# Moving an encoder block's first sums to GpSimd, with four buffers for its input and the rope tables later

## The chip, the cores and the metric

One Trainium2 chip, 8 cores. Each core runs the same program on one of the 8 batch rows; nothing is exchanged between cores. The metric is the device time of the slowest core, in microseconds (us).

## What is computed

The reference is one encoder layer. Only its beginning is touched by the change:

```python
h = rms_norm(x, g_mix)
proj = h @ w_in
c_q, c_kv, k_rope, dq, dk, dv = jnp.split(proj, split_pts, axis=-1)
q = rms_norm(c_q, g_q_lat) @ w_uq          # 8 MLA heads
kv = rms_norm(c_kv, g_kv_lat) @ w_ukv
k_rope = apply_rope(k_rope, cos_r, sin_r)
dq, dk = apply_rope(dq, cos_d, sin_d), apply_rope(dk, cos_d, sin_d)
lam = exp(sum(lambda_q1 * lambda_k1)) - exp(sum(lambda_q2 * lambda_k2)) + lambda_init
```

After it come the two attentions, an output projection, a cross attention into 256 memory tokens, a SwiGLU network and a last RMSNorm. Per core x is 2048 tokens by 2048 features, float32.

## The kernel before

The program is a row of stages; each writes its results to DRAM scratch tensors that the next one reads. The order on every engine is written out by hand, with semaphores between the engines. The change touches the first stage alone (`pool_s1`, `sp_s1`, `act_s1`, `dve_s1`, `pe_s1`).

**Tiles.** x arrives transposed, features on partitions. A token block `tb` has 512 tokens, and its 2048 features come as four tiles `g` of 128 x 2048 float32 (1 MB), so there are 16 tiles `a = 4*tb + g`. They pass through two buffers, `xs_t[a % 2]`. For each tile VectorE (DVE) multiplies by the gain into bfloat16 `hT` (L462, four instructions, semaphore `h_done`), ScalarE (ACT) squares the float32 tile (L352 for the first tile of a block, straight into `acc4`; L355 in place for the other three; semaphore `x_sq`), and DVE adds the squared tile to `acc4` (L468, `x_add`). After the fourth tile DVE folds `acc4` from 2048 to 1024 to 512 columns (L471, L474) into `accr`; the semaphore is `x_fold`. The squares of a block's first tile wait for the fold of the block before, which frees `acc4`.

**The first projection ("latent" part).** TensorE (PE) runs, for each of the four token blocks, seven groups `ch` of 16 matmuls (L637) over `hT`: groups 0 to 3 are c_q, 4 and 5 c_kv, 6 the rope key. w_in comes in pieces `w` of 0.5 MB into a ring of 7 (`NW`); GpSimd (POOL) issues them and the DMA casts float32 to bfloat16. In block 0 group `ch` waits for piece `ch`. After group 3 PE sums `accr` over partitions (L645, waits `x_fold`), DVE makes `epsx` of it (L533), ACT takes Ln and Exp (L395, L397, semaphore `x_r`). Ahead of group 5 PE waits for `x_r`, for four tiny matmuls (L628). Ahead of group 6 it sums the squares of c_q (L141). DVE turns those into a mean (`lat_mean`, L517), ACT into a reciprocal root (L383, L385), and DVE normalizes c_q out of PSUM (`lat_norm(0)`, L523), which frees the banks for the next block's group 0. The rope key is copied by ACT (L410) and swapped by PE (`kr_swap`, L610) right behind group 0 of the next block; the swap needs the bank that `lat_mean(1)` reads, so it waits for that instruction on DVE, in whose queue the block's last x tile, its sums and folds stand first.

**Rope tables.** `pos` is broadcast to 128 partitions, cast (L496), and twice five DVE instructions (L478 to L482) make the angles; ACT takes the sines (L359, L360). The first table set stands ahead of x tiles 0 and 1, the second between tiles 1 and 2. lambda is computed at the very start, from four small broadcasts.

**The stage's second part.** Past block 3 PE waits for the weights `wuq` and `wukv` (`ld_wl`). They lie over `xs_t` and `acc4`, so POOL issues them only after `x_fold` has reached 4 (L148), and w_in piece 7 behind them in the same queue. From there on PE runs 64 more groups of 16 matmuls with the smaller ones between.

Of the kernel before, what the change touches and what calls it, by code (L numbers as in the profile page):

```python
# [65 lines left out]
def build_program():  # L66
# [45 lines left out]
    with es:  # L112
# [59 lines left out]
        xs_t = [AR.f32(4, 512) for _ in range(2)]  # L172
# [17 lines left out]
        lamb = accr.rearrange("p (a b) -> p a b", a=4)  # L190
# [25 lines left out]
        ld_xs = [sem("ld_xs0"), sem("ld_xs1")]  # L216
# [41 lines left out]

        def pool_s1(e):
# [23 lines left out]
        def sp_s1(e):  # L283
            e.dma_start(out=cols[:], in_=cols_d).then_inc(ld_const, 16)
            e.dma_start(out=cf[:], in_=cf_d).then_inc(ld_const, 16)
            for i in range(4):
                e.dma_start(out=lamb[:, i, :], in_=lam_d[i:i + 1, :].partition_broadcast(128)).then_inc(ld_const, 16)
            e.dma_start(out=posi, in_=pos.partition_broadcast(128)).then_inc(ld_pos, 16)
            for a in range(16):
                if a >= 2:  # L290
                    if (a - 2) % 4 == 0:
                        e.wait_ge(x_sq, a - 1)
                        e.wait_ge(h_done, a - 1)
                    else:
                        e.wait_ge(x_add, 3 * ((a - 2) // 4) + (a - 2) % 4)
                e.dma_start(out=xs_t[a % 2], in_=xT[a // 4, a % 4].rearrange("p (c t) -> p c t", c=4)).then_inc(ld_xs[a % 2], 16)
                if a >= 8 and a % 4 == 1:
                    store_kr(e, a // 4 - 2)
# [39 lines left out]
        def act_s1(e, own):  # L338
# [6 lines left out]
            def square(a):  # L345

                tb, g = a // 4, a % 4
                if g == 0:
                    e.wait_ge(ld_xs[a % 2], 16 * (a // 2 + 1))
                    if tb:  # L350
                        e.wait_ge(x_fold, tb)
                    e.activation(out=acc4.rearrange("p (c t) -> p c t", c=4), in_=xs_t[a % 2], func=AF.Square).then_inc(x_sq, 1)  # L352
                else:
                    e.wait_ge(h_done, a + 1)
                    e.activation(out=xs_t[a % 2], in_=xs_t[a % 2], func=AF.Square).then_inc(x_sq, 1)  # L355
# [6 lines left out]
            e.wait_ge(lam_ready, 2)  # L362
            e.activation(out=sm[:, 5:6], in_=sm[:, 5:6], func=AF.Exp).then_inc(lam_exp, 1)
            e.activation(out=sm[:, 6:7], in_=sm[:, 6:7], func=AF.Exp).then_inc(lam_exp, 1)
            table(0, cosd, sind)
            square(0)
            square(1)
            table(1, cosm, sinm)
            square(2)
            square(3)  # L370
            eps6 = sm[:, EPS6:EPS6 + 1]
            for tb in range(4):
# [31 lines left out]
                lat_root(0)  # L404
                if tb < 3:
# [44 lines left out]
        def dve_s1(e, own):  # L450
# [4 lines left out]
            def x_tile(a):  # L455

                tb, g = a // 4, a % 4
                xt = xs_t[a % 2]
                e.wait_ge(ld_xs[a % 2], 16 * (a // 2 + 1))
                for j in range(4):  # L460
                    c = 4 * g + j
                    i = e.tensor_scalar(out=hT[:, c, tb * 512:(tb + 1) * 512], in0=xt[:, j, :], scalar1=cols[:, C_GMIX + c:C_GMIX + c + 1],  # L462
                                        scalar2=None, op0=ALU.mult)
# [25 lines left out]
            e.wait_ge(ld_const, 96)  # L489
            own.done(e.tensor_tensor(out=lamb[:, 0, :], in0=lamb[:, 0, :], in1=lamb[:, 1, :], op=ALU.mult))  # L490
            own.done(e.tensor_tensor(out=lamb[:, 2, :], in0=lamb[:, 2, :], in1=lamb[:, 3, :], op=ALU.mult))
            own.settle()
            e.reduce_sum(out=sm[:, 5:6], in_=lamb[:, 0, :], axis=AX.X).then_inc(lam_ready, 1)
            e.reduce_sum(out=sm[:, 6:7], in_=lamb[:, 2, :], axis=AX.X).then_inc(lam_ready, 1)
# [1454 lines left out]
```

## Time and profile before

| | us |
|---|---|
| median of 3 runs | 4178.08 |
| lowest and highest of them | 3795.83, 4327.57 |
| the profiled execution's own time | 3797.26 |
| its span (slowest core, core 0) | 3795.6 |
| PE busy in the span | 3525.1 (93%) |
| DVE, ACT, POOL busy | 943.6, 1041.3, 294.4 |

The span runs from the first to the last instruction of the slowest core. PE is busy 93% of it; the second line of the page's slices shows where it is not, above all in the first two of forty slices (95 us each). Times in the rows below are counted from the span's start.

### The profile page before, as it was taken

What the parts mean: (1) busy time and instruction counts of PE and PEld (TensorE: products, weight loads), DVE (VectorE), ACT (ScalarE), POOL (GpSimd) and SP (SyncE); (2) the same over time, 40 slices, a digit from 0 to 9 for tenths busy, and PEclk for the clock granted to TensorE, in tenths of its full rate; (3) what the DMA queues carried; (4) which work ended last, traced back from release to release, by engine and by line L of the source; (5) the groups of instructions that cost most, each with busy time, mean ns of one, the idle gap of its engine ahead of it and who ended that gap; (6) DMA issues with size and microseconds to landing.
All of it is one profiled execution on the core that took longest, in us unless ns stands there. A gap on an engine that the chain in (4) does not pass through costs nothing.

```text
span 3795.6 us, 50426 instructions; the slowest of 8 cores (3775.8 to 3795.6 us)
## 1 busy us (share of the span) xinstructions
PE 3525.1 (93%) x19090; PEld 1756.8 (46%) x19090; DVE 943.6 (25%) x1886; ACT 1041.3 (27%) x1307; POOL 294.4 (8%) x466
## 2 busy tenths in 40 slices
PE   3799998699999997888789999999999999999997
PEld 1344444577755554333334444444444444444443
DVE  4637510343311112333641001100112111110013
ACT  3332222577777762112430000000001000000001
POOL 0000000000000000000440000000000000000000
PEclk8899998899999998899999999999999999999999
DMA  6353434311122218878654344447655645446643
GB/s 154 92 122 89 90 93 118 87 46 47 35 58 57 64 49 188 191 160 221 181 171 86 70 79 77 71 94 158 133 100 137 126 92 102 90 92 143 124 86 109
DMA packets 164859, 406.24 MB, mean 107 GB/s; under 512 B 62352, under 2 KB 79760, under 8 KB 151568
## 3 DMA queue, kind: packets, MB, share of 16 engines
q0 software_dynamic: 57120, 191.00, 29.9%
q1 hardware_dynamic: 107504, 212.02, 17.3%
q8 instruction: 159, 2.61, 0.3%
q14 instruction: 76, 0.62, 0.1%
HBM read 499.30 MB, written 94.63 MB: 156 GB/s over the span
## 4 chain that ended last, share of the span: by engine, by line
PE 84%; DMA 8%; DVE 3%; issue 2%; ACT 1%; SPq 1%; POOL 0%; DVEq 0%; ACTq 0%; POOLq 0%
PE psA L141 39%; PE psA L1692 8%; PE psB L1692 8%; PE psB L986 6%; PE psB L141 5%; DMA s_x<-arena 5%; PE psB L992 4%; PE psA L967 3%; PE psA L966 3%; PE psA L707 3%; PE psA L958 3%; PE psA L637 1%; DMA arena<-s_mix 1%; PE psB L637 1%; SPq L926 1%
## 5 line engine op out<-in xcount | busy, mean ns | idle before, releaser
L141 PE MATMUL psA<-arena 128*128 128x512 bf16 (+1 forms) x6828 | 1484.2, 378 | 4.9 <-DVE arena L1810 3.4
L141 PEld LDWEIGHTS psA<-arena 128*128 128x128 bf16 x6828 | 668.6, 98 | 806.8 <-issue 10.7
L1019 ACT ACTIVATE arena<-psA 128x1024 bf16<-128x1024 f32 x512 | 523.4, 1023 | 232.9 <-PE psA L958 135.4
L141 PE MATMUL psB<-arena 128*128 128x512 bf16 (+1 forms) x1812 | 429.7, 391 | 60.3 <-DVE arena L1497 21.1
L1733 ACT ACTIVATE arena<-psA 128x512 bf16<-128x512 f32 x176 | 105.1, 597 | 1083.5 <-PE psA L141 1083.5
L820 POOL DMA_DIRECT2D arena<-w_st x328 | 173.5, 535 | 2779.8 <-PE psB L141 1146.5
L1766 DVE TENSOR_TENSOR arena<-psA,arena 128x512 bf16<-128x512 f32 x176 | 121.8, 692 | 1059.8 <-PE psA L141 1053.8
L141 PEld LDWEIGHTS psB<-arena 128*128 128x128 bf16 x1812 | 180.1, 101 | 292.9 <-issue 109.5
L1692 PE MATMUL psA<-arena 128*128 128x512 bf16 x1408 | 312.5, 379 | 2.7 <-DVE arena L1766 2.7
L1692 PE MATMUL psB<-arena 128*128 128x512 bf16 x1408 | 312.5, 379 | 0.0
L986 PE MATMUL psB<-arena 128*128 128x257 bf16 x2048 | 273.1, 276 | 39.7 <-DVEq L1043 27.0
L986 PEld LDWEIGHTS psB<-arena 128*128 128x128 bf16 x2048 | 185.9, 98 | 106.1 <-issue 72.6
L1692 PEld LDWEIGHTS psA<-arena 128*128 128x128 bf16 x1408 | 137.6, 98 | 169.6 <-issue 4.2
L1692 PEld LDWEIGHTS psB<-arena 128*128 128x128 bf16 x1408 | 137.8, 98 | 166.1
L1752 ACT ACTIVATE arena<-arena 128x512 f32<-128x512 f32 x64 | 40.3, 630 | 575.1 <-DVE arena L1810 575.1
L967 PE MATMUL psA<-arena 128*128 128x512 bf16 x512 | 194.0, 379 | 0.0
L966 PE MATMUL psA<-arena 128*128 128x512 bf16 x512 | 194.0, 379 | 0.0
L958 PE MATMUL psA<-arena 128*128 128x256 bf16 x1024 | 156.6, 277 | 12.9 <-DMA arena<-s_qkd 12.9
L992 PEld LDWEIGHTS psB<-arena 128*128 128x128 bf16 x2048 | 119.9, 96 | 100.0 <-issue 99.4
L992 PE MATMUL psB<-arena 128*128 128x129 bf16 x2048 | 157.0, 218 | 1.8 <-ACT arena L1019 1.1
L1810 DVE TENSOR_TENSOR arena<-psA,arena 128x512 f32<-128x512 f32 x32 | 22.0, 687 | 519.0 <-PE psA L1692 519.0
L637 PE MATMUL psA<-arena 128*128 128x512 bf16 x256 | 68.0, 431 | 64.1 <-DVE arena L462 59.3
(160 smaller groups left out, 1964.0 us busy)
## 6 DMA issues: line engine op xcount, KB each, us to landing
arena<-w_st POOLq DMA_DIRECT2D x328, 512.0 KB, 8.8
arena<-s_x SPq DMA_DIRECT2D x40, 1024.0 KB, 12.2
s_x<-arena SPq DMA_DIRECT2D x24, 1024.0 KB, 9.0
arena<-xT SPq DMA_DIRECT2D x16, 1024.0 KB, 4.9
arena<-xT SPq DMA_DIRECT2D x32, 512.0 KB, 6.2
s_x<-arena SPq DMA_DIRECT2D x32, 512.0 KB, 9.3
yT<-arena SPq DMA_DIRECT2D x16, 1024.0 KB, 4.2
arena<-w_in POOLq DMA_DIRECT2D x62, 256.0 KB, 6.4
```

What stands on the lines that cost most here:

```text
L141: last = e.matmul(out=out, lhsT=lhs(c), rhs=rhs(c), start=c == 0, stop=c == n - 1)
L637: m = e.matmul(out=bank(ch), lhsT=wcol(ch)[:, c, :], rhs=hT[:, c, tsl], start=c == 0, stop=c == 15)
L707: m = e.matmul(out=bank(i % 3), lhsT=hT[:, c, t * 128:(t + 1) * 128], rhs=wval(w + c // 4)[:, c % 4, :], start=c == 0, stop=c == 15)
L820: e.dma_start(out=ring[q % NR][:, c0:c0 + 2048], in_=w_st[stream[q]][:, c0:c0 + 2048]).then_inc(ld_ring[q % NR], 16)
L958: i = e.matmul(out=psA[:, c0 + j * 256:c0 + (j + 1) * 256], lhsT=k_[:, si, kt * 128:(kt + 1) * 128], rhs=q_[:, si, qi * 256:(qi + 1) * 256 ...
L966: e.matmul(out=b, lhsT=k_[:, 0, ksl], rhs=q_[:, 0, qsl], start=True, stop=False)
L967: i = e.matmul(out=b, lhsT=krz[h % 2][:, ksl], rhs=q_[:, 1, qsl], start=False, stop=True)
L986: i = e.matmul(out=o_bank(u, qc), lhsT=P[:, j * 256 + qc * 128:j * 256 + (qc + 1) * 128], rhs=vb[ji % 2][:, kt, 0:257], start=kt == 0, sto ...
L992: i = e.matmul(out=o_bank(u, qc), lhsT=P[:, j * 512 + qc * 128:j * 512 + (qc + 1) * 128], rhs=vb[ji % 2][:, kt, 128:257], start=kt == 0 an ...
L1019: e.activation(out=PT[g % 3], in_=psA[:, b0 * 512:(b0 + 2) * 512], func=AF.Exp, scale=scale).then_inc(p_done, 1)
L1692: m = e.matmul(out=d_bank(dc, tbp), lhsT=wd_view(blk)[:, f - f0, dc * 128:(dc + 1) * 128], rhs=actT[:, f, tbp * 512:(tbp + 1) * 512], star ...
L1766: e.tensor_tensor(out=actT[:, f, tk * 512:(tk + 1) * 512], in0=bank(2 * (k % 2) + 1), in1=sgb[k % 2], op=ALU.mult).then_inc(act_done, 1)
```

## The change

Six things are changed, all in the first stage.

1. The adds and folds of the squares go from DVE to POOL (`x_sums`). POOL runs them after issuing w_in pieces 0 to 6, block by block, and the loads of `wuq`, `wukv` and piece 7 on stand behind the fourth block's sums, as before.
2. x's tiles 0 to 11 use four buffers instead of two; the third and fourth lie in the part of `hT` that belongs to block 3, as eight pieces of 1 KB per partition each. Tiles 12 to 15 use the first two.
3. SyncE issues x tiles 0 to 2 right behind `cols`, then `cf` and `pos`, then tiles 3 to 5, then the four lambda broadcasts.
4. `cb` is issued behind piece 0 and is waited for at group 6 only.
5. Angles and sines come behind x tiles 0 to 3 on DVE and ACT (mla table first); lambda is computed in blocks 1 and 2.
6. On ACT the squares of the next block's first two tiles stand behind `lat_square(1)` and `lat_square(3)` instead of ahead of all of them.

```diff
-        xs_t = [AR.f32(4, 512) for _ in range(2)]
+        xs_t = [AR.f32(2048) for _ in range(2)]
...
+        xs_t = [v.rearrange("p (c t) -> p c t", c=8) for v in xs_t] + [hT[:, 8 * k:8 * k + 8, 1536:2048].bitcast(F32) for k in range(2)]
+        def xs_buf(a):
+            return a % 4 if a < 12 else a % 2
...
+        def x_sums(e, tb):
+            for g in range(1, 4):
+                a = 4 * tb + g
+                e.wait_ge(x_sq, a + 1)
+                if g > 1:
+                    e.wait_ge(x_add, 3 * tb + g - 1)
+                sums = acc4.rearrange("p (c t) -> p c t", c=8)
+                e.tensor_tensor(out=sums, in0=sums, in1=xs(a), op=ALU.add).then_inc(x_add, 1)
+            e.wait_ge(x_add, 3 * tb + 3)
+            e.tensor_tensor(out=acc4[:, 0:1024], in0=acc4[:, 0:1024], in1=acc4[:, 1024:2048], op=ALU.add).then_inc(pool_own, 1)
+            e.wait_ge(pool_own, tb + 1)
+            if tb:
+                e.wait_ge(col_mm, tb)
+            e.tensor_tensor(out=accr, in0=acc4[:, 0:512], in1=acc4[:, 512:1024], op=ALU.add).then_inc(x_fold, 1)
...
-            for w in range(4):
+            load(0)
+            e.dma_start(out=cb[:], in_=cb_d).then_inc(ld_cb, 16)
+            for w in range(1, 7):
                 load(w)
-            e.dma_start(out=cb[:], in_=cb_d).then_inc(ld_cb, 16)
-            for w in range(4, 7):
-                load(w)
+            for tb in range(4):
+                x_sums(e, tb)
             e.wait_ge(x_fold, 4)
...
-            e.wait_ge(lam_ready, 2)
-            e.activation(out=sm[:, 5:6], in_=sm[:, 5:6], func=AF.Exp).then_inc(lam_exp, 1)
-            e.activation(out=sm[:, 6:7], in_=sm[:, 6:7], func=AF.Exp).then_inc(lam_exp, 1)
-            table(0, cosd, sind)
-            square(0)
-            square(1)
-            table(1, cosm, sinm)
-            square(2)
-            square(3)
+            for a_ in range(4):
+                square(a_)
+            table(0, cosm, sinm)
+            table(1, cosd, sind)
...
-                if tb < 3:
-                    square(4 * tb + 4)
-                    square(4 * tb + 5)
                 for ch in range(4):
                     lat_square(ch)
+                    if tb < 3 and ch in (1, 3):
+                        square(4 * tb + 4 + ch // 2)
...
-                if g:
-                    e.wait_ge(x_sq, a + 1)
-                    e.wait_ge(x_add, 3 * tb + g - 1)
-                    e.tensor_tensor(out=acc4, in0=acc4, in1=xt.rearrange("p c t -> p (c t)"), op=ALU.add).then_inc(x_add, 1)
-                if g == 3:
-                    e.wait_ge(x_add, 3 * tb + 3)
-                    step(e.tensor_tensor(out=acc4[:, 0:1024], in0=acc4[:, 0:1024], in1=acc4[:, 1024:2048], op=ALU.add))
-                    if tb:
-                        e.wait_ge(col_mm, tb)
-                    e.tensor_tensor(out=accr, in0=acc4[:, 0:512], in1=acc4[:, 512:1024], op=ALU.add).then_inc(x_fold, 1)
...
-            e.wait_ge(ld_pos, 16)
+            for a_ in range(4):
+                x_tile(a_)
+            e.wait_ge(ld_pos, 32)
             step(e.tensor_copy(out=posf, in_=posi))
+            table(1, cosm, sinm)
             table(0, cosd, sind)
-            x_tile(0)
-            x_tile(1)
-            table(1, cosm, sinm)
-            x_tile(2)
-            x_tile(3)
```

## Rows read from the trace of the kernel before

**Rows 1.** Busy time by stretch: start:end us, length, busy (count) PE PEld DVE ACT POOL, PEclk, DMA, GB/s.

```profile
207.00:560.00 353.00, 352.36 (x1633) 159.81 (x1634) 170.79 (x250) 104.13 (x175) 17.17 (x33) 1.00 0.40 96
```

**Rows 2.** Timeline of PE, 0 to 330 us: start, us, engine, line, tiles, count, idle before.

```profile
64.65 13.47 PE L637 MATMUL psA<-arena 128*128 128x512 bf16 x52 [6.70 <-DVE arena L462]
...
84.42 1.02 PE L628 MATMUL psB<-ones_f,arena 128*128 128x1 f32 x8 [1.98 <-ACT arena L397]
...
96.87 3.61 PE L637 MATMUL psA<-arena 128*128 128x512 bf16 x16 [1.52 <-DVE arena L523]
105.92 0.59 PE L610 MATMUL psB<-arena,cb_sb 128*128 128x512 bf16 x1 [5.43 <-DVE arena L517]
106.30 12.29 PE L637 MATMUL psA<-arena 128*128 128x512 bf16 x48
...
207.64 3.61 PE L141 MATMUL psA<-arena 128*128 128x512 bf16 x16 [1.53 <-DVE arena L523]
```

**Rows 3.** Who waited for whom, 0 to 208 us: total, times, longest.

```profile
PE psB L610 <- DVE arena L517: 15.7, 3, 5.4
```

**Rows 4.** Timeline of all engines, 0 to 110 us: angles, tiles, squares.

```profile
24.36 1.23 DVE L496 CAST arena<-arena 128x2048 f32<-128x2048 int32 x1 [3.01 <-DMA arena<-pos]
...
36.33 1.68 DVE L462 TENSOR_SCALAR arena<-arena,cols_sb 128x512 bf16<-128x512 f32 x4 [0.28 <-DMA arena<-xT]
...
45.62 1.28 DVE L478 TENSOR_SCALAR arena<-arena,cf_sb 128x2048 f32<-128x2048 f32 x1
...
54.27 1.67 DVE L462 TENSOR_SCALAR arena<-arena,cols_sb 128x512 bf16<-128x512 f32 x4
...
56.26 1.99 ACT L360 ACTIVATE arena<-arena,sm 128x2048 f32<-128x2048 f32 x1
...
96.54 1.67 DVE L462 TENSOR_SCALAR arena<-arena,cols_sb 128x512 bf16<-128x512 f32 x4
...
98.61 1.91 ACT L355 ACTIVATE arena<-arena 128x2048 f32<-128x2048 f32 x1 [4.83 <-DVE arena L462]
100.42 0.58 ACT L410 ACTIVATE arena<-psB 128x512 bf16<-128x512 f32 x1
```

**Rows 5.** Groups by line and form, 0 to 210 us: count, busy, mean ns, idle before.

```profile
L468 DVE TENSOR_TENSOR arena<-arena 128x2048 f32<-128x2048 f32 x12 | 27.5, 2293 | 36.6 <-ACT arena L355 36.6
...
L359 ACT ACT_TABLE_LOAD x1 | 1.3, 1283 | 11.5 <-DVE arena L482 11.5
```

**Rows 6.** The same over the whole span, POOL.

```profile
L894 POOL TENSOR_TENSOR arena<-arena 128x512 f32<-128x512 f32 x60 | 79.0, 1316 | 21.5 <-ACT arena L1432 15.3
```

**Rows 7.** One line's instructions on DVE, 1797 to 1855 us: ns min/median/max, starts, forms.

```profile
L1524 DVE TENSOR_TENSOR arena<-psB,arena x31: 678/692/693, 1797.5 to 1848.2; 128x512 f32<-128x512 f32 x31
...
L1562 DVE SCALAR_TENSOR_TENSOR arena<-arena,cols_sb x7: 740/1150/2046, 1841.2 to 1854.4; 128x512 bf16<-128x512 f32 x7
```

**Rows 8.** Busy time by stretch of 2 us (columns as in rows 1).

```profile
10.00:12.00 2.00, 0.00 (x0) 0.00 (x0) 0.00 (x0) 0.00 (x0) 0.00 (x0) 1.00 0.39 66
12.00:14.00 2.00, 0.00 (x0) 0.00 (x0) 0.00 (x0) 0.00 (x0) 0.00 (x0) 1.00 1.12 218
...
182.00:184.00 2.00, 2.00 (x6) 0.69 (x5) 1.83 (x4) 0.00 (x0) 0.30 (x1) 0.50 0.91 163
```

**Rows 9.** DMA queues, 24 to 28 us: packets, MB, share of 16 engines.

```profile
q1 hardware_dynamic: 92, 0.72, 66.5%
q0 software_dynamic: 85, 0.16, 31.1%
```

**Rows 10.** Timeline of POOL, 150 to 260 us.

```profile
179.06 1.42 POOL L148 DMA_DIRECT2D arena<-w_uq  x2 [169.44 <-DVE arena L474]
...
181.16 1.14 POOL L270 DMA_DIRECT2D arena<-w_in  x2
```

**Rows 11.** Landing after issue: L270 at 181 us (core 0), then L148 on core 1.

```profile
DMA to landing us min/median/max: 21.3/21.8/22.3
...
DMA to landing us min/median/max: 6.6/9.6/15.8
```

More of the change, by code:

```diff
@@ L189, in build_program @@
         accr = AR.f32(512)
-        lamb = accr.rearrange("p (a b) -> p a b", a=4)
         mark = AR.off
@@ L209, in build_program, with xs, have_xs @@
         ropeu, ropew, s_u = AR.f32(512), AR.f32(512), AR.f32(512)
+        lamb = s_u.rearrange("p (a b) -> p a b", a=4)
         rcol = sm[:, 24:40]
+        xs_t = [v.rearrange("p (c t) -> p c t", c=8) for v in xs_t] + [hT[:, 8 * k:8 * k + 8, 1536:2048].bitcast(F32) for k in range(2)]
+        def xs_buf(a):
+            return a % 4 if a < 12 else a % 2
+        def xs(a):
+            return xs_t[xs_buf(a)]
+        def have_xs(e, a):
+            e.wait_ge(ld_xs[xs_buf(a)], 16 * sum(1 for k in range(a + 1) if xs_buf(k) == xs_buf(a)))
+        ld_lam = sem("ld_lam")
         ld_cb, ld_const, ld_pos = sem("ld_cb"), sem("ld_const"), sem("ld_pos")
@@ L284, in sp_s1 @@
             e.dma_start(out=cols[:], in_=cols_d).then_inc(ld_const, 16)
[L285 to L288, printed above, removed]
             for a in range(16):
[L290 to L293, printed above, removed]
-                    else:
-                        e.wait_ge(x_add, 3 * ((a - 2) // 4) + (a - 2) % 4)
-                e.dma_start(out=xs_t[a % 2], in_=xT[a // 4, a % 4].rearrange("p (c t) -> p c t", c=4)).then_inc(ld_xs[a % 2], 16)
+                b = xs_buf(a)
+                if a >= 4:
+                    last = max(k for k in range(a) if xs_buf(k) == b)
+                    if last % 4 == 0:
+                        e.wait_ge(x_sq, last + 1)
+                        e.wait_ge(h_done, last + 1)
+                    else:
+                        e.wait_ge(x_add, 3 * (last // 4) + last % 4)
+                e.dma_start(out=xs(a), in_=xT[a // 4, a % 4].rearrange("p (c t) -> p c t", c=8)).then_inc(ld_xs[b], 16)
+                if a == 2:
+                    e.dma_start(out=cf[:], in_=cf_d).then_inc(ld_pos, 16)
+                    e.dma_start(out=posi, in_=pos.partition_broadcast(128)).then_inc(ld_pos, 16)
+                if a == 5:
+                    for i in range(4):
+                        e.dma_start(out=lamb[:, i, :], in_=lam_d[i:i + 1, :].partition_broadcast(128)).then_inc(ld_lam, 16)
                 if a >= 8 and a % 4 == 1:
@@ L404, in act_s1 @@
                 lat_root(0)
+                if tb == 2:
+                    e.wait_ge(lam_ready, 2)
+                    e.activation(out=sm[:, 5:6], in_=sm[:, 5:6], func=AF.Exp).then_inc(lam_exp, 1)
+                    e.activation(out=sm[:, 6:7], in_=sm[:, 6:7], func=AF.Exp).then_inc(lam_exp, 1)
                 if tb < 3:
@@ L529, in dve_s1 @@
                     x_tile(4 * tb + 5)
+                if tb == 1:
+                    e.wait_ge(ld_lam, 64)
+                    own.done(e.tensor_tensor(out=lamb[:, 0, :], in0=lamb[:, 0, :], in1=lamb[:, 1, :], op=ALU.mult))
+                    own.done(e.tensor_tensor(out=lamb[:, 2, :], in0=lamb[:, 2, :], in1=lamb[:, 3, :], op=ALU.mult))
+                    own.settle()
+                    e.reduce_sum(out=sm[:, 5:6], in_=lamb[:, 0, :], axis=AX.X).then_inc(lam_ready, 1)
+                    e.reduce_sum(out=sm[:, 6:7], in_=lamb[:, 2, :], axis=AX.X).then_inc(lam_ready, 1)
                 e.wait_ge(xn_mm, tb + 1)
@@ L559, in dve_s1 @@
             e.wait_ge(lat_n, 8)
+            e.wait_ge(lam_exp, 2)
+            step(e.tensor_tensor(out=sm[:, 7:8], in0=sm[:, 6:7], in1=sm[:, 5:6], op=ALU.subtract))
+            own.done(e.tensor_scalar(out=sm[:, NEGLAM:NEGLAM + 1], in0=sm[:, 7:8], scalar1=-0.2, scalar2=None, op0=ALU.add))
             def turn(i):
```

35 lines of the change are left out of this document (15 added, 20 removed).

## The prediction, made before the changed kernel ran

> **What bounds the kernel now.** I first asked how far the change can reach. From 207 us on PE is busy 352.36 of 353 us [rows 1]: past the first stage's latent part nothing that this change touches can make PE faster, and a later or earlier start is handed on one for one. So the whole case is the time at which PE begins the 64 groups: 207.64 us [rows 2]. What each of the four token blocks costs PE by itself: seven groups of 16 matmuls at 3.61 us (the last end is modelled, so some 3.45 each) and about 4 us of small ones, 28 us; four of them are 112 us. The gap to 207.64 is 95 us, so not even a perfect front gives more than 2.5% of 3796.
>
> Then the timeline of PE. Block 0's last x tile releases PE at 64.65 us and block 1 begins at 96.87; blocks 1, 2, 3 take (207.64 - 96.87) / 3 = 36.9 us each against 28 of work [rows 2]. In each there is one large gap, ahead of the rope key's swap: 15.7 us in three, ended by DVE's L517 [rows 3]. That instruction had been ready long before; it stood in DVE's queue behind the last x tile's multiplications (96.54), the wait for its square (until 100.5), the add of 2.29 us and both folds [rows 4, 5]. Behind the gap PE runs slowly for a while: 48 matmuls in 12.29 us where 3 x 3.45 = 10.4 would do, and behind the third gap a stretch has a granted clock of 0.50, the 1.2 GHz level [rows 2, 8]. A smaller gap of 1.5 us at each block's start is the latency of L517, two activations and L523; the change leaves it.
>
> **The change part by part: A, block 0.** *Loads.* DMA gets going at 12 us (66, then 218 GB/s) [rows 8]. `pos` is there at 24.3 and x tile 1 at 36.3: two tiles in 12 us, 6 us per MB, while w_in's pieces are on their way too [rows 4]. The two queues take turns packet by packet: 92 packets against 85 in 4 us, but 0.72 MB against 0.16 [rows 9], so whatever stands on SyncE's queue gets about four fifths of the bytes. With x first: tiles 0, 1, 2 at 18, 24, 30, `pos` at 35, tile 3 at 41, the fourth buffer making the last two possible at once. Multiplied at 42.8 (1.67 us), against 64.65. The bounds: 35, if the slow first 12 us pass x's own packets as well, and 51, if the 1 KB pieces of tiles 2 and 3 become packets of their own and take turns one by one. w_in's pieces get slower in exchange (about 0.2 MB in 4 us): I put piece 3 at 52 and piece 6 near 74; PE reaches them a few us before or after that, which the wait below covers. `cb`, moved up, costs 0.1 MB ahead of piece 1, hidden; `cf` is 2 KB.
>
> *Where that gain goes.* The angles and sines now stand behind all four tiles. DVE: cast 1.3 and twice 8.65 us (45.62 to 54.27) [rows 4]: 42.8 + 18.6 = 61.5. Beside it POOL adds the fourth square. Whether DVE then waits is the unknown price of this case. Rows: an add of 128x512 takes POOL 1316 ns [rows 6], so I estimate 4.6 us for 2048 columns, 2.35 and 1.3 for the folds (between 4 x 1.26 and that less a fixed part). Beside such adds, a DVE instruction with two SBUF inputs went from 0.74 us to a median of 1.15 and a maximum of 2.05, while one with an input in PSUM stayed at 0.69 [rows 7]. So a wait for up to one whole POOL instruction exists for two-SBUF forms; whether the multiplications and casts (one SBUF input) wait is not shown. I take the rows' case: two of the five angle instructions wait, +3.5, angles ready at 65 (bounds 61.5 and 69.5, all 8.2 us of POOL's work serialized). ACT then takes two sines, 4 us, to 69 [rows 4]. Only now come, in its queue, four squares of PSUM banks (0.6 each), two of x tiles (1.9 each), a table load (1.28) and Ln and Exp (L410's size) [rows 4, 5]: 6.2 + 2.7, so `x_r` at 78. PE, through with group 4 at some 65 to 70, stands ahead of L628 until then. From L628 to block 1 before: 96.87 - 84.42 = 12.45 [rows 2]. Block 1 begins at 90.4 instead of 96.9: **A = -6.4**. The 20 us won on x are mostly waited away behind the sines.
>
> **B, blocks 1 to 3.** Sums gone from DVE, L517 follows the multiplications at 98.3 and is no longer last; ACT's copy L410 is, at 101.0 [rows 4], while group 0 ends near 100.3. The gap shrinks from 5.4 to 0.8: -4.6, three times. Of the slow matmuls behind it (1.9 us) I give back 1.2 each. New waits: POOL starts on the last square at 100.5 and is through at 100.5 + 4.6 + 2.35 + 1.3 + handovers = 109.1, with port waits 110; PE needs it at 111.7, behind group 3 (kr swap at 101.2, three groups of 3.45), so it is just hidden, by 1.7 us. But ACT's square of the next block's first tile now waits for that fold, and behind it in ACT's queue wait two PSUM squares, another tile's square and Ln/Exp: 110 + 1.9 + 1.2 + 1.9 + 1.4 = 116.4, against 115.9 for group 4's end plus its handover: 1.5 us of wait ahead of L628, and 0.8 for a tile multiplication on DVE that itself waits for POOL. That holds in blocks 1 and 2 (block 3 has no x tiles behind it). **B = 3 x (-4.6 - 1.2) + 2 x 2.3 = -12.8.** Bounds by the port's two ends: -18 (no waits and the whole slow stretch back) and +2 (below). The multiplications now write through a split view and tiles 2 and 3 are strided; same elements, at nothing. lambda's few small instructions (0.3 us each) lie in waits of DVE and ACT. The wait of x tile 12 for all of block 2's sums is met: its data has to pass POOL's add anyway, and PE wants it 20 us later.
>
> **C, the end of block 3.** `wuq`, `wukv` and piece 7 go out at 179.06 with the fourth fold, piece 7's second half at 181.7, landing 22.3 later: 204.0 [rows 10, 11]. That is 25 us after the fold and was hidden, since PE came for them at 207.64, 28.6 after it. Now the fold is POOL's and late: PE's group 3 ends 1.7 us behind it, and from there to the stage's second part are three groups, the small matmuls and the 1.5 us gap: 17.2 us after the fold. A new wait of 25 - 17.2: **C = +7.8** (bounds: 2.8 with core 1's landing, where `wukv` came 15.8 us after its issue [rows 11], 17.2 after the fold, and piece 7 some 2.8 behind it by my estimate, 20 in all; and 10, when the fold itself is what PE waited for).
>
> **Sum.** -6.4 - 12.8 + 7.8 = -11.4 us, on the profiled execution's own 3797.26 (span 3795.6): 3785.9, so 3786, 0.3% down. The median of the three runs shown is 381 us above that execution, far more than any term here; I forecast on the execution's scale, which is that of the lowest run.
>
> **The rivals.** *POOL becomes the bound (ends slower).* DVE's multiplications and casts wait for POOL's instructions too. The place: from the last square (100.5) to group 3's end (111.7) are 11.2 us and POOL needs 8.6 by itself; it decides once DVE's turns take over 2.6 us there. In that stretch stand the four two-SBUF instructions of the rope key and the tables (0.69 each) and eight multiplications (0.42 each): 6.2 us. Excess 3.6, paid by PE ahead of L645 in three blocks: B = 3 x (-4.6) + 3 x 3.6 + 2 x 2.3 = +1.6, with no slow matmuls won back. A = -2 (angles at 69.5), C = +10, since PE now waits for the fold: +9.6, 3807; with only half the turns falling there, 3798. For it: VectorE runs 2048 columns of a one-input form in 1.28 us and of a two-input form in 2.29 [rows 4, 5], two different ways through its ports; against it: nothing in the rows shows POOL stopping the fast way. Chance 0.28. In a sentence of its own: the Trainium skill, "SBUF — State Buffer", section "Who interferes with whom", says that forms running in a two-port mode, cast and tensor_scalar among them, and forms with two SBUF inputs block GpSimd or are blocked for a whole instruction; by that rule it is this rival, and the rows so far agree for the two-input half alone (0.74 to 2.05 us).
>
> *The port costs nothing.* A = -10, B = 3 x (-4.6 - 1.9) + 2 x 0.8 = -18, C = +7.8: -20, 3777. Against it stands L1562's 2.05 us. Chance 0.15.
>
> *x comes no sooner* (the change's first aim fails): tile 3 at 51, A = +3.6, sum -1.4, 3796. The one-by-one turns of rows 9 speak for it if pieces are packets. Chance 0.15.
>
> *The last loads are covered* (they fly as on core 1): C = +2.8, 3781. Chance 0.05. My forecast: 0.37.
>
> **How the numbers follow.** 3786, of the likeliest case. The cases span 3777 to 3807; one execution differs from another by about 0.1% (3795.83 lowest, 3797.26 profiled), 4 us either way and as much again for another chip. 3769 to 3806 leaves out the upper end of the first rival and the deepest of the second. 2% is 76 us, about what a measurement of this kernel can tell from no change; no case comes near, and even a perfect front hardly would: within 2% 0.96, faster 0.02, slower 0.02, for what I have not seen.
>
> **What would show it.** A: DVE's fourth multiplication near 43 us, the second set of angles ending near 65, PE's wait ahead of L628 in block 0 of 8 us or more on ACT's Exp. B: gaps at the swap below 1 us, released by ACT; POOL's 2048-column add at 4.6 us; waits ahead of the block sum near zero (forecast) or 3 us and more (first rival); multiplications stretched from 0.42 to several us if casts and multiplications are blocked. C: a gap of about 8 us on DMA ahead of the second part. Wrong it would be above all if POOL's adds cost far from 4.6 us, or if piece 5 or 6 of w_in lands behind 80 us and PE waits for it.

## The result, and the profile after

| | before | after |
|---|---|---|
| median | 3953.01 us (22 runs) | 3818.43 us (22 runs) |
| lowest run | 3789.08 us | 3803.36 us |
| PE begins the stage's second part, cores 4 to 7 | 202.7, 204.8, 201.5, 206.0 us | 207.6, 212.9, 208.6, 212.7 us |

The ratio after/before is 1.0026, 95% interval 1.0014 to 1.0037: some 10 us slower (5 to 14), where 11 us faster was forecast, and within 2% either way. In the profiled execution of the changed kernel the cores 0 to 3 ran at a lower granted clock (0.853 against 0.97), as happens to either kernel, which also moves the medians above; so every row below is of core 5, for the kernel before too, whose core 5 stands 0.2 to 2.9 us ahead of the core 0 of [rows 2].

The timeline of PE on core 5 before the change, cut to what starts a block, waits for the swap, or starts the second part (start, us, engine, line, tiles, count, idle before and who ended it).

```profile
83.58 1.02 PE L628 MATMUL psB<-ones_f,arena 128*128 128x1 f32 x8 [0.99 <-ACT arena L397]
94.35 3.61 PE L637 MATMUL psA<-arena 128*128 128x512 bf16 x16 [1.52 <-DVE arena L523]
103.40 0.58 PE L610 MATMUL psB<-arena,cb_sb 128*128 128x512 bf16 x1 [5.43 <-DVE arena L517]
...
204.77 3.61 PE L141 MATMUL psA<-arena 128*128 128x512 bf16 x16 [1.53 <-DVE arena L523]
```

The same view of the changed kernel. L665 is the former L637, L654 the tiny matmuls (L628), L637 the swap (L610).

```profile
34.38 1.86 PE L665 MATMUL psA<-arena 128*128 128x512 bf16 x4 [13.34 <-DVE arena L499]
54.43 13.47 PE L665 MATMUL psA<-arena 128*128 128x512 bf16 x52 [18.18 <-DVE arena L499]
...
92.18 1.84 PE L654 MATMUL psB<-ones_f,arena 128*128 128x1 f32 x8 [19.98 <-ACT arena L428]
93.88 6.44 PE L665 MATMUL psB<-arena 128*128 128x512 bf16 x16
...
106.59 3.61 PE L665 MATMUL psA<-arena 128*128 128x512 bf16 x16 [1.52 <-DVE arena L538]
110.66 0.38 PE L637 MATMUL psB<-arena,cb_sb 128*128 128x512 bf16 x1 [0.46 <-ACT arena L445]
110.88 10.52 PE L665 MATMUL psA<-arena 128*128 128x512 bf16 x48
...
127.03 1.02 PE L654 MATMUL psB<-ones_f,arena 128*128 128x1 f32 x8 [1.33 <-ACT arena L428]
...
134.42 1.87 PE L141 MATMUL psB<-arena,cb_sb 128*128 128x512 bf16 x4 [2.88 <-ACT sm L380]
...
212.85 5.00 PE L141 MATMUL psA<-arena 128*128 128x512 bf16 x16 [8.73 <-DMA arena<-w_in]
```

Three things are to be seen. Block 1 begins at 106.59 instead of 94.35, **12.2 us later**: ahead of L654 PE stands in one wait of 20 us, where the kernel before waited 0.99 (L628). Blocks 1 to 3 are **11.4 us shorter** together (from block 1's start to where the second part could begin without the new wait, 212.85 - 7.2 = 205.65: 99.1 against 110.4): the swap's wait of 5.4 is 0.46, and the 48 matmuls behind it take 10.5. And the second part waits **7.2 us more** (8.73 less 1.53), for w_in. Unrounded, 12.24 - 11.36 + 7.20 = 8.08, which is 212.85 - 204.77. B and C come out near the forecast's; A has its sign turned. On cores 4, 6 and 7 it is the same picture: block 1 begins 11.2, 14.5 and 10.6 us later, and the second part 4.9, 7.1 and 6.8.

Where A went, in the timeline of all engines on core 5 of the changed kernel:

```profile
15.91 1.67 DVE L499 TENSOR_SCALAR arena<-arena,cols_sb 128x512 bf16<-128x512 f32 x4 [5.50 <-DMA arena<-xT]
...
32.56 1.68 DVE L499 TENSOR_SCALAR arena<-arena,cols_sb 128x512 bf16<-128x512 f32 x4 [14.98 <-DMA arena<-xT]
...
52.61 1.67 DVE L499 TENSOR_SCALAR arena<-arena,cols_sb 128x512 bf16<-128x512 f32 x4 [18.37 <-DMA arena<-xT]
...
56.49 4.68 POOL L283 TENSOR_TENSOR arena<-arena 128x2048 f32<-128x2048 f32 x1 [15.55 <-ACT arena L392]
...
56.92 5.33 DVE L506 TENSOR_SCALAR arena<-arena 128x2048 f32<-128x2048 f32 x1
...
61.31 3.14 POOL L285 TENSOR_TENSOR arena<-arena 128x1024 f32<-128x1024 f32 x1
...
62.36 3.18 DVE L507 TENSOR_SCALAR arena<-arena 128x2048 f32<-128x2048 f32 x1
...
65.64 3.17 DVE L508 TENSOR_TENSOR arena<-arena 128x2048 f32<-128x2048 f32 x1
...
79.97 1.91 ACT L396 ACTIVATE arena<-arena 128x2048 f32<-128x2048 f32 x1 [4.85 <-DVE arena L509]
```

x tiles 2 and 3, which go to the new buffers, take 16.7 and 20.0 us after the tile before them. And L506, L507, two of the angles' instructions with **one** SBUF input, take 5.33 and 3.18 us beside POOL's add and fold; free of POOL, on the second set, each takes 1.23. L508, with two SBUF inputs, takes 3.17 for 2.29.

### The profile page after: what moved, and what is told of

Its sections match the earlier page's. It is cut to its first block, busy times and chain, and to the rows that moved or that the text cites. A ratio compares the mean times of both kernels' runs of the same rounds, so it can differ in the third digit from the quotient of the medians.

```text
span 4211.6 us, 50420 instructions; the slowest of 8 cores (3787.6 to 4211.6 us)
## 1 busy us (share of the span) xinstructions
PE 3988.9 (95%) x19090; PEld 1870.8 (44%) x19090; DVE 930.2 (22%) x1866; ACT 1041.5 (25%) x1306; POOL 366.1 (9%) x486
## 3 DMA queue, kind: packets, MB, share of 16 engines
q8 instruction: 159, 2.61, 0.3%
## 4 chain that ended last, share of the span: by engine, by line
PE 90%; DMA 3%; DVE 3%; issue 1%; SPq 1%; ACT 1%; POOL 0%; DVEq 0%; ACTq 0%; POOLq 0%
PE psA L141 41%; PE psB L141 11%; PE psA L1720 9%; PE psB L1720 9%; PE psB L1014 6%; PE psB L1020 3%; PE psA L995 3%; PE psA L994 3%; PE psA L735 3%; PE psA L986 3%; DMA arena<-xT 1%; DMA arena<-w_in 1%; SPq L954 1%; DMA arena<-s_mix 1%; DVE arena L499 0%
## 5 line engine op out<-in xcount | busy, mean ns | idle before, releaser
L141 PE MATMUL psA<-arena 128*128 128x512 bf16 (+1 forms) x6828 | 1751.0, 426 | 11.7 <-DMA arena<-w_in 9.5
L141 PEld LDWEIGHTS psA<-arena 128*128 128x128 bf16 x6828 | 731.2, 107 | 1017.5 <-issue 884.5
L141 PE MATMUL psB<-arena 128*128 128x512 bf16 (+1 forms) x1812 | 486.7, 431 | 30.4 <-DVE arena L1552 11.5
L1720 PE MATMUL psA<-arena 128*128 128x512 bf16 x1408 | 378.9, 436 | 2.7 <-DVE arena L1794 2.7
L1720 PE MATMUL psB<-arena 128*128 128x512 bf16 x1408 | 378.9, 436 | 0.0
L141 PEld LDWEIGHTS psB<-arena 128*128 128x128 bf16 x1812 | 193.8, 108 | 306.0 <-issue 278.6
L1720 PEld LDWEIGHTS psA<-arena 128*128 128x128 bf16 x1408 | 153.0, 109 | 220.2 <-issue 220.2
L1720 PEld LDWEIGHTS psB<-arena 128*128 128x128 bf16 x1408 | 153.2, 109 | 216.5 <-issue 216.5
L1014 PEld LDWEIGHTS psB<-arena 128*128 128x128 bf16 x2048 | 185.1, 98 | 104.8 <-issue 71.5
L995 PE MATMUL psA<-arena 128*128 128x512 bf16 x512 | 198.4, 387 | 0.0
L994 PE MATMUL psA<-arena 128*128 128x512 bf16 x512 | 198.3, 387 | 0.0
L1020 PEld LDWEIGHTS psB<-arena 128*128 128x128 bf16 x2048 | 125.1, 98 | 97.7 <-issue 96.3
L735 PE MATMUL psA<-arena 128*128 128x512 bf16 x512 | 118.1, 384 | 4.1 <-DMA arena<-w_in 4.1
## 6 DMA issues: line engine op xcount, KB each, us to landing
arena<-s_x SPq DMA_DIRECT2D x40, 1024.0 KB, 11.4
```

Source lines behind the costliest of these rows:

```text
L141: last = e.matmul(out=out, lhsT=lhs(c), rhs=rhs(c), start=c == 0, stop=c == n - 1)
L735: m = e.matmul(out=bank(i % 3), lhsT=hT[:, c, t * 128:(t + 1) * 128], rhs=wval(w + c // 4)[:, c % 4, :], start=c == 0, stop=c == 15)
L994: e.matmul(out=b, lhsT=k_[:, 0, ksl], rhs=q_[:, 0, qsl], start=True, stop=False)
L995: i = e.matmul(out=b, lhsT=krz[h % 2][:, ksl], rhs=q_[:, 1, qsl], start=False, stop=True)
L1014: i = e.matmul(out=o_bank(u, qc), lhsT=P[:, j * 256 + qc * 128:j * 256 + (qc + 1) * 128], rhs=vb[ji % 2][:, kt, 0:257], start=kt == 0, sto ...
L1020: i = e.matmul(out=o_bank(u, qc), lhsT=P[:, j * 512 + qc * 128:j * 512 + (qc + 1) * 128], rhs=vb[ji % 2][:, kt, 128:257], start=kt == 0 an ...
```

## Experiments

All are the changed kernel with one edit, unless the text says otherwise. The first three ran together, then the next four, then the last three.

**1. The new buffers in one piece.** `hT` is laid out by token block, so that the third and fourth buffer are 8 KB in a row per partition. Nothing else moves.

```diff
-        hT = AR.bf(16, S)
+        hT = AR.bf(16 * S).rearrange("p (b c t) -> p b c t", b=4, c=16)
...
-... [hT[:, 8 * k:8 * k + 8, 1536:2048].bitcast(F32) for k in range(2)]
+... [hT[:, 3, 8 * k:8 * k + 8, :].bitcast(F32) for k in range(2)]
```

> The changed kernel with one edit: hT is laid out block by block (block, chunk, token), so that the third and fourth x buffer are 8 KB in one piece per partition instead of eight pieces of 1 KB. Theory (the queues take turns packet by packet, and a piece is a packet): the program's hardware-queue packets fall from 112880 to 107504, x tile 3 lands near 40 us instead of 52, block 1 begins near 95 us instead of 106 (core 5), and the second part's start, 212.85, comes 11 us earlier; time 0.3% below the changed kernel. Rival (the front is short of DMA bytes, whatever the pieces): tile 3 still lands at 50 us or later and the time doesn't move.

Ratio to before 0.9978 (0.9959 to 0.9997), lowest run 3783.14 us. The DMA's queues on core 5 between 20 and 28 us (packets, MB, share of 16 engines) before this edit, in the changed kernel:

```profile
DMA packets 886, 1.26 MB, mean 158 GB/s; under 512 B 48, under 2 KB 491, under 8 KB 886
...
q0 software_dynamic: 443, 0.81, 79.5%
q1 hardware_dynamic: 443, 0.45, 24.1%
```

And with it, the same view, then the tiles and the start of block 1 in its timeline:

```profile
DMA packets 492, 2.27 MB, mean 283 GB/s; under 512 B 54, under 2 KB 54, under 8 KB 269
...
q1 hardware_dynamic: 247, 1.83, 65.4%
q0 software_dynamic: 245, 0.44, 37.8%
```

```profile
19.20 5.91 DVE L499 TENSOR_SCALAR arena<-arena,cols_sb 128x512 bf16<-128x512 f32 x4 [2.10 <-DMA arena<-xT]
29.25 4.03 DVE L499 TENSOR_SCALAR arena<-arena,cols_sb 128x512 bf16<-128x512 f32 x4 [4.14 <-DMA arena<-xT]
...
84.34 3.61 PE L665 MATMUL psA<-arena 128*128 128x512 bf16 x16 [1.53 <-DVE arena L538]
```

The turns stay one for one in both (443 to 443, 247 to 245). What changed is what x moves per turn: 0.45 MB in 443 packets is 1.0 KB, 1.83 in 247 is 7.4 KB. Tile 3 lands at 29.3 instead of 52.6, block 1 begins 22.3 us sooner, and the kernel goes from slightly slower than before to slightly faster. The two tiles' multiplications, 1.67 us alone, take 5.91 and 4.03 here beside POOL's adds. Layout alone is shown to be the cause: on core 5 the kernels with the split buffers multiply tile 3 at 50 to 53 us, those of experiments 1, 9 and 10 at 29 to 31 (in experiments 6 and 8 the tile stands behind the angles).

**2. Sums back on VectorE**, inside the changed order.

```diff
-            for tb in range(4):
-                x_sums(e, tb)
```

and the adds and folds behind each tile's multiplications in `x_tile`, as before.

> The changed kernel with the adds and folds of the squares back on VectorE, where they stood before; everything else as changed. Theory (POOL's adds stop VectorE's two-port and two-input instructions): the two sets of angles take 18.6 us instead of 25.6, against 4 us for the fourth tile's add and folds ahead of them, block 1 begins 2 to 4 us earlier; the 5.4 us gap ahead of the swap returns (blocks 1 to 3 together 11 us longer than in the changed kernel), the fold is early again and the wait for w_in's piece 7 falls from 8.7 us to 2 or less. In sum the second part starts 0 to 4 us later than in the changed kernel. Rival (the port costs nothing, POOL's sums are a gain by themselves): angles as long as in the changed kernel, second part 10 us later or more.

Lowest run 3846.57 us; block 1 at 107.31, then blocks of 45.1, 43.7 and 40.3 us, with the swap's waits back (5.13, 4.38, 4.38). With POOL still, the angles took 18.7 us (59.21 to 77.95) instead of 25.7. The rest was a miss, for two reasons. ScalarE's squares, placed late by the new order, now held VectorE (6.44 us ahead of one add). And from about 130 us on core 5, somewhat later on others, to 280 us PE was slower: 16 matmuls take 4.36 us instead of 3.61, at a granted clock of 0.81 (230 to 262 us), between the two levels; all eight cores start the second part so.

```profile
236.36 4.36 PE L141 MATMUL psA<-arena 128*128 128x512 bf16 x16 [0.70 <-DVE arena L546]
```

Why the clock was lower there, no run shows. So the length of these blocks prices neither the sums nor part 1; that part 6 of the change needs part 1 is suggested by the wait of 6.44, not shown.

**3. Angles and sines between the tiles.** `pos` behind x tile 1; the mla angle set behind tile 1, the other behind tile 2, their sines likewise on ScalarE.

```diff
-            for a_ in range(4):
-                x_tile(a_)
+            x_tile(0)
+            x_tile(1)
...
             table(1, cosm, sinm)
+            x_tile(2)
             table(0, cosd, sind)
+            x_tile(3)
```

> The changed kernel with the angles and sines back between the x tiles (positions loaded behind x tile 1; first set between tiles 1 and 2, second between 2 and 3). Theory (block 0 is long because 26 us of angles and 8 us of sines stand behind the last tile): PE's wait of 20 us ahead of the four tiny matmuls of block 0 falls below 3 us, block 1 begins near 88 us instead of 106.6, and the second part's start is 18 us earlier: time 0.45% below the changed kernel, 0.2% below the kernel before. Rival (x's own lateness sets block 0): positions ahead of tiles 2 and 3 push tile 3 to 57 us, and block 1 begins at 100 us or later.

Ratio 0.9963 (0.9933 to 0.9994). Tile 3 is multiplied at 51.36 (tile 4 directly after it), behind the second angle set and hardly sooner than the 52.61 of the changed kernel, but the wait ahead of the tiny matmuls is 2.82 us and block 1 begins at 86.10, 20.5 us sooner.

```profile
51.36 3.25 DVE L501 TENSOR_SCALAR arena<-arena,cols_sb 128x512 bf16<-128x512 f32 x8
```

The angles lie in the time VectorE waits for x. So either cure, a fast x or angles off its tail, is worth some 20 us at block 1, and they don't add: experiment 6 has both and begins block 1 at 82.01.

**4. GpSimd's sums cut to 8 columns** (the first fold too, the last one a copy of 512 columns; the squares of each block's first tile are scaled by 16). This kernel leaves out most of the sum of squares, so its result is another one; it prices GpSimd's work and its hold on VectorE together.

```diff
-                sums = acc4.rearrange("p (c t) -> p c t", c=8)
+                sums = acc4.rearrange("p (c t) -> p c t", c=8)[:, 0, 0:8]
```

> The changed kernel with POOL's adds cut to 8 columns and the last fold to a copy of 512 columns; the first tile's squares are scaled by 16 in its place, so most of the sum of squares is left out, while all semaphores and the other engines' work stay. It prices POOL's work and its hold on the port together. Theory (both cost): angles 18.6 us instead of 25.6 (A down 7), the waits of 1.3 and 2.9 us ahead of the tiny matmuls and of the block of ones gone in blocks 1 and 2 (B down 8), the fold 8 us earlier and with it the wait for piece 7 (C down 8): second part 20 to 24 us earlier. Rival (they are hidden): within 3 us of the changed kernel.

3774.63 us (one execution), the second part at 185.58: 27 us sooner than in the changed kernel. x tile 3 lands at 49.87. Its angles:

```profile
51.46 1.22 DVE L520 CAST arena<-arena 128x2048 f32<-128x2048 int32 x1
...
54.18 1.23 DVE L506 TENSOR_SCALAR arena<-arena 128x2048 f32<-128x2048 f32 x1
55.51 1.23 DVE L507 TENSOR_SCALAR arena<-arena 128x2048 f32<-128x2048 f32 x1
...
68.13 2.29 DVE L509 SCALAR_TENSOR_TENSOR arena<-arena 128x2048 f32<-128x2048 f32 x1
...
185.58 3.61 PE L141 MATMUL psA<-arena 128*128 128x512 bf16 x16 [1.53 <-DVE arena L538]
```

18.96 us (51.46 to 70.42) against 25.67: POOL's sums cost the angles 6.7 us. Blocks 1 and 2 take 29.8 us each instead of 35.2 and 34.2 (block 3, with no x tiles behind it, takes 29.7 in both), and the wait for w_in is gone on five of the eight cores and 2.4 to 3.0 us on the others, since the fold that frees the weights' region comes early.

**5. The last loads.** Piece 7 of w_in first; PE waits for `wuq` only behind the first group, for `wukv` where it is used.

```diff
+            load(7)
             load_w(e, wuq, ...
-            load_w(e, wukv, wview(w_ukv, 0, 2, 0, 2048), ld_wl)
+            load_w(e, wukv, wview(w_ukv, 0, 2, 0, 2048), ld_wl2)
```

> The changed kernel with w_in's piece 7 issued ahead of wuq and wukv, and PE waiting for wuq behind its first group of 16 and for wukv only where the first group reads it. Theory (the 7 to 11 us ahead of the second part are these 25 us of loads behind a later fold): the gap falls to the 1.5 us on VectorE that it was before, the first group runs in 3.6 us instead of 5.5, second part 7 to 9 us earlier, time 0.2% below the changed kernel. Rival (DMA is full, the order alone brings nothing): the gap only moves behind the first group, gain below 3 us.

The wait is 1.53 us on DVE on core 5 again, and the second part begins at 200.9, 202.7, 201.2, 203.9 on cores 4 to 7, 6.6 to 10.1 us sooner. The time is 3796.56 and 3797.06 us, beside 3798.80 and 3803.29 of before: C was a real term, and it goes by the order of three loads and their waits.

**6. Experiments 1, 3 and 5 in one kernel.**

> Contiguous x buffers, angles between the x tiles and the new order of the last loads together, sums on GpSimd. Theory (three separate losses, the first two in one chain): x tile 3 near 35 us, no wait of 3 us or more ahead of the tiny matmuls of block 0, block 1 begins near 72 to 76 us (each edit alone: 85 and 87), blocks as before it 34.3 us, second part near 172 to 176; time 0.8 to 0.9% below the kernel before. Rival (with x early, w_in's pieces or PE at its lower clock set block 0): block 1 no earlier than 83 us, and the two edits do not add.

3771.93 to 3777.70 us, 0.7% under the same two of before. Block 1 at 82.01, later than hoped: tile 3 is multiplied at 47.53 behind the second angle set, one of whose instructions took 6.40 us beside POOL (bare 2.29). The two edits do not add, as the rival had it, but for another reason than its own.

**7. The kernel before, with the last add and the folds of blocks 1 to 3 behind the norm of the next group.** The swap's cause by itself, with no GpSimd.

```diff
-                if g:
+                if g and (g < 3 or tb == 0):
...
+                if tb < 3:
+                    last_sum(tb + 1)
```

> The kernel before with one edit: on VectorE the last tile's add and both folds of a block stand behind lat_norm(1) instead of ahead of lat_mean(1). Theory (what was wrong in blocks 1 to 3 was an order, not an engine): the 5.4 us gap ahead of the swap falls below 1 us three times and the slow stretch behind it goes, blocks of 31 to 33 us instead of 36.9, second part 12 to 16 us earlier unless the later fold brings the load wait of up to 6 us: time 0.2 to 0.4% below the kernel before, with no port in it. Rival (POOL is needed, since the fold would come too late for PE's sum behind group 3): a wait ahead of that sum of 3 us or more and no gain.

3797.58 and 3801.64 us: nothing gained. The swap's waits are gone, but what follows them is to be seen in PE's timeline:

```profile
101.08 0.38 PE L621 MATMUL psB<-arena,cb_sb 128*128 128x512 bf16 x1 [0.75 <-ACT arena L410]
121.32 1.84 PE L639 MATMUL psB<-ones_f,arena 128*128 128x1 f32 x8 [5.20 <-ACT arena L397]
...
159.12 1.84 PE L639 MATMUL psB<-ones_f,arena 128*128 128x1 f32 x8 [5.32 <-ACT arena L397]
...
208.82 5.04 PE L141 MATMUL psA<-arena 128*128 128x512 bf16 x16 [8.34 <-DMA arena<-w_in]
```

The later fold holds ScalarE's next square (6.00 us), which stands ahead of the squares and Ln/Exp that PE wants: 5.2 us there for 5.1 won at the swap. The rival had expected a wait of 3 us or more one step earlier, at the sum behind group 3. And the late fold frees the weights' region late (issued at 183.88 instead of 176.25), for 8.34 us of wait: C without GpSimd. Placing the sums later paid nothing here with ScalarE's order left as it was; part 6 of the change alters that order.

**8. Experiment 6 with ScalarE's late squares moved.**

```diff
-                    if tb < 3 and ch in (1, 3):
-                        square(4 * tb + 4 + ch // 2)
+                    if tb < 3 and ch == 1:
+                        square(4 * tb + 4)
...
-                    square(4 * tb + 6)
+                    square(4 * tb + 5)
...
+                if tb < 3:
+                    square(4 * tb + 6)
```

> The previous version e7 (row buffers contiguous, angles and sines between x's tiles 0/1 and 2/3, piece 7 and the three waits at the end changed, sums on GpSimd), with ScalarE's two late squares of each block moved: that of tile 4tb+5 from behind chunk 3's root to behind the squares of chunk 4, that of tile 4tb+6 behind the root of chunk 4's norm. In the trace of the changed kernel and of e7 the norm's small matmuls wait 1.3 us and the ones-vector matmuls 2.9 us in each of blocks 1 to 3 on ScalarE, behind such a square. Theory (the square stands ahead of the latent work on ScalarE): up to 3 x 4 = 12 us less, blocks of 31 to 32 us instead of 34.4, time near 3766. Rival (GpSimd's four sums of a block, 4.5 us each plus the folds, then come later and the buffer swap waits for the folds): the swap's wait grows from 0.46 by what the squares were put off, some 3 us a block, and the time stays at e7's 3772 to 3778.

Ratio 0.9924 (0.9884 to 0.9964); 3763.23 to 3775.14 us, and 3795.24 in the profiled execution, beside some 3766 forecast. On core 6, blocks 1, 2, 3 take 31.1, 30.7 and 33.0 us (81.12, 112.24, 142.97, 175.98), the 2.88 us waits are gone, and the swap's wait grew to 0.46, 1.19, 1.57, less than the rival wanted. The theory's blocks of 31 to 32 us are nearly there in two of three. (Cores 4 and 5 of this execution show the 4.36 us for 16 matmuls of experiment 2, at a granted clock of 0.81 from 100 to 240 us, so they are left aside.)

**9. As 8, with x's first four tiles ahead, one angle set behind them and the second inside block 0.**

```diff
-            table(0, cosd, sind)
...
+                if tb == 0:
+                    table(0, cosd, sind)
...
-                    e.wait_ge(sin_done, 4)
+                    e.wait_ge(sin_done, 2)
```

> Sums on GpSimd still, row buffers contiguous, piece 7 and the end's waits as before, ScalarE's squares placed as in e9, and the rope angles split: x's tiles 0 to 3 first on VectorE, the first of the two angle sets directly behind them, the second only inside block 0 behind the tile of chunk 6; the sines follow on ScalarE in the same two places. Theory (block 1 of e7 at 82 was held by VectorE: one angle set of some 10 us between tiles 1 and 2, and the second between 2 and 3): tile 3 is multiplied soon after it lands at 29, block 0's norm ends near 60 and block 1 starts near 66 to 70, 12 to 16 us ahead of e7, second part near 165 to 170 if the loads of its weights keep up, time near 3762 to 3768. Rival 1 (the weights' loads set the second part: they wait for the region behind x's buffers): the second part waits on w_in for what was won, time stays near 3772. Rival 2 (GpSimd's sums of block 0 end late whatever VectorE does, four of 4.5 us and the folds behind ScalarE's squares): the small matmuls of block 0 wait again, block 1 stays at 78 to 82.

Ratio 0.9914 (0.9894 to 0.9933), 3757.66 to 3765.28 us: the lowest of all, though its interval and that of experiment 8 overlap. Timeline of PE on core 5:

```profile
33.49 13.66 PE L673 MATMUL psA<-arena 128*128 128x512 bf16 x52 [6.31 <-DVE arena L504]
...
58.50 1.84 PE L662 MATMUL psB<-ones_f,arena 128*128 128x1 f32 x8 [6.42 <-DMA arena<-w_in]
...
73.55 3.61 PE L673 MATMUL psA<-arena 128*128 128x512 bf16 x16 [2.06 <-DVE arena L542]
```

Block 1 begins at 73.55 on core 5, at 79.5 to 80.8 on cores 4, 6 and 7, and between 73 and 82 on all eight, not at 66 to 70. One part is the weights' stream: PE waits 6.42 us for w_in's pieces, with x's packets seven times as large as in the changed kernel (7.4 against 1.0 KB in experiment 1). That x's packets hold the pieces up is argued from the shares there, not shown. None of this experiment's expectations had it, though the rival of experiment 6 did. The other part is GpSimd's hold on VectorE again. On core 4 the second angle set met two of POOL's adds:

```profile
60.55 10.54 POOL L283 TENSOR_TENSOR arena<-arena 128x2048 f32<-128x2048 f32 x2 [14.57 <-ACT arena L393]
61.38 5.35 DVE L512 TENSOR_SCALAR arena<-arena 128x2048 f32<-128x2048 f32 x1
...
66.83 6.41 DVE L513 TENSOR_TENSOR arena<-arena 128x2048 f32<-128x2048 f32 x1
...
75.55 0.68 DVE L536 SCALAR_TENSOR_TENSOR arena<-psB,arena 128x512 f32<-128x512 f32 x1
```

5.35 and 6.41 for a bare 1.23 and 2.29 are 8.2 us, and L536, which block 1 waits for, stands behind them.

**10. As 9, with the sums on VectorE, spread** (each directly behind another tile's multiplications, the folds behind the norm of group 1) and none on GpSimd.

```diff
-            for tb in range(4):
-                x_sums(e, tb)
...
+                if tb < 3:
+                    x_addup(4 * tb + 5)
...
+                    x_addup(4 * tb + 7)
```

> As e10, with the sums of x's squares back on VectorE, but spread: the sum of each tile directly behind the multiply of the tile before it or two places after its square, the last one and the folds behind the norm of chunk 1, so that none stands between a tile and the work that waits for it. GpSimd adds nothing. Theory (what cost the kernel before was where VectorE did the sums, at the swap of buffers, not that VectorE did them; and GpSimd's sums hold VectorE's own instructions up): no VectorE instruction takes more than its bare length (L512 and L523 at their 2 to 3 us and not 5 to 6), the blocks take 31 to 32 us, and the time is that of e10 or up to 5 us below. Rival (VectorE's 4 sums and folds, some 10 us a block, push x's tiles back and the swap waits again): blocks of 36 to 37 us as in the kernel before, swap waits of 3 to 5 us, time 6 to 10 us above e10.

Ratio 0.9942 (0.9920 to 0.9963), 3766 to 3785 us: some 10 us behind experiment 9, though no VectorE instruction is stretched. On core 5 blocks 1 and 2 take 35.8 and 31.9 us against 34.4 and 30.4, and the swap waits 0.66, 0.00 and 1.56, not 3 to 5. But over the eight cores of the two traces the second part begins at 176.5 us on average against 174.3, only 2.2 later; what follows it, the same work in both kernels, takes 3584.5 against 3572.7. So the rival of the expectation holds in size (6 to 10 us) and not in mechanism, and most of the difference lies behind the stretch that the edit touches, where its cause stays open.

## Why the prediction was wrong

**The step that failed is A**, above all its first number: "tile 3 at 41". It is 52.6 on core 5 and 49.5 to 52.6 on all eight. The text itself held the condition, "51, if the 1 KB pieces of tiles 2 and 3 become packets of their own and take turns one by one", and gave it 0.15 as a rival, while [rows 9] showed the turns one by one. That rival's own sum was +3.6 for A, not +12.2, since it was priced alone: no case had x late, the angles stretched and the clock down together. Experiment 1 shows that condition to be the cause; with it removed, tile 3 is there at 29.3, sooner than the 41. The estimate of a slow first 12 us for x was off too, harmlessly: tile 0 was there at 8.6 us.

Against the forecast's 90.4 for block 1, the measured 106.59 is 16.2 later (the other 2.5 us between A's -6.4 and +12.2 are core 5's own start of 94.35 against core 0's 96.87), and the terms fill it: multiplied at 54.2 instead of 42.8, +11.4; angles 25.7 us instead of 22.2 (42.8 to 65), +3.5; from the angles to the tiny matmuls 12.3 (79.87 to 92.18) instead of 13, -0.7; from there to block 1 14.4 instead of 12.45, +2.0. The last is the long wait's own price: the group behind it took 6.44 us instead of 3.6, at a granted clock of 0.52 from 92 to 100 us, close to the 1.2 GHz level, after 20 us in which PE had done nothing. The kernel before had 1.00 from 84 to 94 on this core, and 10.8 us from its tiny matmuls to block 1; the forecast's 12.45 already held a group of 5.30 us on core 0.

**The price of the port** was a term of A. The forecast took "two of the five angle instructions wait, +3.5"; three waited, and 7.1 were paid, 25.7 against 18.6 (6.7 against the 18.96 measured in experiment 4), close to the bound of 8.2. One-input forms wait: L506 5.33 us against 1.23. The Trainium skill, "SBUF — State Buffer", section "Who interferes with whom", names these forms among those that block or are blocked for a whole instruction; the row and the 1.23 of experiment 4 agree with it. The first rival drew its premise from this, rightly, and its place wrongly: the block sum (L673) waited for nothing in any block. Behind block 1's last square it was VectorE that waited: three of the two-input instructions of the rope key and tables took 1.27, 2.83 and 1.75 us for 0.69 each, off PE's path, while POOL's add and folds took their bare 4.52, 2.61 and 1.47 and ended 2.1 us ahead of the block sum. POOL's own times were near: 4.49 to 4.53, 2.61 and 1.47 us for 4.6, 2.35 and 1.3; beside the angles they were 4.68, 3.14 and 2.06.

**B** came out near, -11.4 against -12.8, and in part by luck, as two misses cancel. Its mechanism held: the swap waits 0.46 each (0.8 forecast), -14.3 in three against -13.8, and the new wait in blocks 1 and 2 ahead of the tiny matmuls is 1.33 and 1.15 (1.5 forecast). But the three runs of 48 matmuls behind the swap fell from 38.0 to 31.6 us, -6.4 where 3.6 was given back; and a wait further on, 2.88 us twice at L141 on ACT's L380, was missed:

```profile
128.65 3.06 DVE L499 TENSOR_SCALAR arena<-arena,cols_sb 128x512 bf16<-128x512 f32 x4 [3.48 <-DMA arena<-xT]
...
131.80 1.91 ACT L392 ACTIVATE arena<-arena 128x2048 f32<-128x2048 f32 x1 [4.43 <-DVE arena L499]
```

L380 stands behind the square of the next block's third tile, which part 6 left where it was. That square waits for the tile's multiplications, and these come late: 3.48 us for x, and 3.06 instead of 1.67 beside POOL's add. Experiment 8 puts the square behind L380, and the wait is gone on every core.

**C** was right, +7.2 against +7.8 (6.1, 5.8 and 9.2 on cores 4, 6 and 7): the fold ended at 188.5, the loads were issued from 189.06, PE could have begun 17.2 us after the fold, as forecast, and began 24.4 after it, released by w_in (25 forecast). Experiment 5 takes it out, experiment 7 brings it back without GpSimd.

**The whole.** B and C as measured give -4.2; A at +12.2 makes +8.1 on core 5. Behind the long wait the second part's first group takes 5.00 us instead of 3.61, which no term had, so 9.5; the ratio's 1.0026 is 10 us. That a later start is handed on one for one could not be read from single executions: from the start of the second part to the end a core takes 3574 to 3588 us before the change and 3580 to 3594 on cores 4 to 7 after it, a scatter as large as the change's effect. With tile 3 at 29 instead, the same change is 0.2% faster than the kernel before (experiment 1), and with its angles, squares and last loads placed by what waits for them 0.9% (experiment 9), of the 2.5% that a perfect front could give.

## What to carry to other kernels

When a new buffer is carved out of another tensor, look at its longest run of bytes per partition before anything else: where two queues take turns by packets, that run sets its share of the bandwidth (here 1.0 or 7.4 KB a turn). A chain of work put behind an arrival adds its whole length to it. Here either the earlier arrival or the moved chain brought some 20 us, and both together 24.6, so do not add such gains up. A long wait can cost a second time in the clock behind it. Work taken off VectorE's queue onto GpSimd is still felt there, so count it on both; and with each sum moved later, ask which buffer it frees, and for whose load.

## What the runs showed that was not expected

- Two queues at one for one, counted in packets, held in both layouts; x's share of the bytes went from 0.45 of 1.26 MB to 1.83 of 2.27 MB, and the total from 158 to 283 GB/s, by the layout of the destination alone.
- A one-input VectorE instruction of 1.23 us took up to 5.37 us (core 7, experiment 9) beside a GpSimd add of 4.5, and GpSimd's fold of 1024 columns 3.14 instead of 2.61 in return, while instructions with an input in PSUM stayed at 0.68 to 0.69.
- With every stretch of VectorE gone (experiment 10) the kernel was still 10 us slower than with GpSimd's help, but only 2.2 us of that stand at the start of the second part. What makes the rest was not settled, and so neither was whether being blocked costs less than carrying the sums.
- A granted clock of 0.81, between the two levels, held for 100 us and more in experiment 2 and on two cores of experiment 8, with 4.36 us for 16 matmuls instead of 3.61.
